# mLSTM gates, row maxima and score banks: one product per gate, maxima spread by selector matmuls, one bank each

**Profiler page.** One profiled execution on the slowest core, in us unless ns is written; L12 is line 12 of the kernel. 1 busy time (PEld: TensorE's weight loads), 2 busy tenths in 40 slices (PEclk: granted clock), 3 DMA queues, 4 the chain that ended last, 5 costly groups with the idle time before them and its releaser, 6 DMA issues.

```text
span 1275.0 us, 15358 instructions
## 1 busy us (share of the span) xinstructions
PE 1144.0 (90%) x5436; PEld 811.5 (64%) x5436; DVE 909.6 (71%) x1849; ACT 497.9 (39%) x962; POOL 337.0 (26%) x311
## 2 busy tenths in 40 slices
PE   5998999999799999987788878777889999999998
PEld 4978999999655554443333433323336887999787
DVE  5985887786779767777677766677756786666544
ACT  3656454445523222222222222221524477555432
POOL 4000000000356544555554445454451000000000
PEclk8999999999899999999999988899999999999999
DMA  9874387677899999999999999999997523355550
GB/s 357 324 300 163 134 314 266 230 314 296 337 420 419 427 426 426 425 427 427 426 426 427 426 427 427 426 427 425 428 422 303 181 99 130 136 181 184 198 198 33
DMA packets 58272, 406.72 MB, mean 319 GB/s; under 512 B 6964, under 2 KB 7172, under 8 KB 9684
## 3 DMA queue, kind: packets, MB, share of 16 engines
q0 software_dynamic: 38752, 273.55, 51.3%
q1 hardware_dynamic: 19444, 132.19, 27.7%
HBM read 404.66 MB, written 1.06 MB: 318 GB/s over the span
## 4 chain that ended last, share of the span: by engine, by line
PE 43%; DMA 30%; DVE 14%; ACT 7%; issue 5%; POOL 1%; SPq 0%; DVEq 0%; POOLq 0%; ACTq 0%
DMA gbuf<-in_peer_uv,ei 19%; PE bank L834 11%; DMA ring<-in_peer_uv,ei 9%; PE bank L486 5%; PE bank L490 5%; PE bank L487 5%; DVE half L1514 4%; ACT half L1046 4%; PE bank L766 3%; PE bank L1020 2%; PE bank L1021 2%; PE bank L1022 2%; DMA ya<-in_weights 1%; DVE gbuf L1976 1%; PE bank L507 1%
## 5 line engine op out<-in xcount | busy, mean ns | idle before, releaser
L834 PE MATMUL bank<-gbuf,dg 128*128 128x512 f32 x540 | 260.0, 626 | 51.9 <-ACT dg L1326 51.8
L1514 DVE TENSOR_TENSOR half<-ring,half 128x1024 fp32r<-128x1024 f32 x175 | 212.7, 1222 | 123.8 <-ACT half L1046 123.5
L834 PEld LDWEIGHTS bank<-gbuf,dg 128*128 128x128 f32 x540 | 105.2, 199 | 194.2 <-issue 121.7
L1976 DVE CUSTOM_DVE_ANT_0 gbuf<-gbuf,h2t 128x1024 f32<-128x1024 f32 x135 | 165.4, 1226 | 80.8 <-DMA gbuf<-in_peer_uv,ei 78.6
L1046 ACT ACTIVATE half<-ring 128x1024 fp32r<-128x1024 f32 x175 | 182.9, 1052 | 102.2 <-PE bank L1022 45.6
L2325 POOL DMA_INDIRECT gbuf<-in_peer_uv,ei x135 | 166.1, 1230 | 182.7 <-PE bank L834 118.1
L834 PE MATMUL bank<-ring,dg 128*128 128x512 f32 x356 | 173.9, 626 | 31.6 <-ACT dg L1326 30.5
L1318 ACT ACTIVATE za<-za 128x4 f32<-128x4 f32 x62 | 12.7, 205 | 398.4 <-DVE za L1976 398.3
L2325 POOL DMA_INDIRECT ring<-in_peer_uv,ei x89 | 108.1, 1214 | 174.0 <-DVE ei L1949 76.4
L834 PEld LDWEIGHTS bank<-ring,dg 128*128 128x128 f32 x356 | 70.3, 201 | 123.6 <-issue 83.2
L1976 DVE CUSTOM_DVE_ANT_0 ring<-ring,h2t 128x1024 f32<-128x1024 f32 x89 | 108.8, 1225 | 55.6 <-DMA ring<-in_peer_uv,ei 55.1
(11 more groups left out here) (434 smaller groups left out, 1916.4 us busy)
## 6 DMA issues: line engine op xcount, KB each, us to landing
ring<-in_weights SPq DMA_DIRECT2D x114, 1024.0 KB, 5.0
gbuf<-in_weights SPq DMA_DIRECT2D x4, 1024.0 KB, 11.2
gbuf<-in_peer_uv,ei POOLq DMA_INDIRECT x135, 22.5
wq_place<-in_weights SPq DMA_DIRECT2D x2, 1024.0 KB, 6.9
bcs<-in_b_ada POOLq DMA_DIRECT2D x3, 512.0 KB, 10.9
ring<-in_peer_uv,ei POOLq DMA_INDIRECT x89
xs<-in_x SPq DMA_DIRECT2D x2, 512.0 KB, 4.3
ya<-in_weights SPq DMA_DIRECT2D x1, 1024.0 KB, 17.0
```

What stands on the lines that cost most here:

```text
L834: r = e.matmul(acc[a][j][:, :], dg[:, i % 4, :], expert_rows(i)[:, 1024 + 512 * j:1536 + 512 * j], start=h == 0 and k == 0, stop=h == 7 an ...
L1514: e.tensor_tensor(l, v, h.bitcast(f32), ALU.subtract).then_inc(*o.inc(s_lov, split(n)))
L1976: e.tensor_tensor_reduce(row, row, h2t[:, ITS[n][0], :], 1.0, 0.0, ALU.mult, ALU.add, za[:, n % 2, i % 16:i % 16 + 1]).then_inc(*o.inc(s_d ...
```

**Old kernel.**

| | before |
|---|---|
| median of 3 runs, us | 1277.42 (1276.76 to 1277.73) |
| profiled execution: time, us | 1276.76 |
| its span, first to last instruction, us | 1275.0 |
| TensorE busy / share of the span | 1144.0 us / 90% |
| VectorE | 909.6 us / 71% |
| ScalarE | 497.9 us / 39% |
| GpSimd | 337.0 us / 26% |
| mean granted TensorE clock | 0.969 |
| chain of waits: TensorE, DMA, VectorE, ScalarE | 43%, 30%, 14%, 7% |

**Reference program.**

```python
    c_gate, b_gate, x_in, q, k, v, o, i_pre, f_pre, ga, gm = jnp.split(h @ w_in, SPLIT_IDX, axis=-1)
    qk = jax.nn.silu(causal_dwconv(jnp.concatenate([q, k], axis=-1), conv_qk_w))
    ig, fg = i_pre + b_igate, f_pre + b_fgate        # 8 heads each
    # per head, with b = cumsum(log_sigmoid(fg)) over time:
    dlog = b[t] - b[s] + ig[s]                       # s <= t, else -inf
    m[t] = max over s of dlog[t, s]
    s_qk = (q @ k.T) * DK ** -0.5 * exp(dlog - m[t])
    h = (s_qk @ v) / max(abs(sum(s_qk)), exp(-m[t]))
```

**Patch.** Five things change together. The gates become two products of 24 matmuls each, input gates and forget gates, so that both lie on partitions 0 to 7 of one bank. The maxima are no longer written to HBM and read back: a selector matmul for each head spreads row `i` of `G[3]` over the partitions of bank 4. Query-key scores then go one head at a time into bank 5, and the outputs of all heads into bank 6. The first four loads of the ada pieces stand one load later in the ring, and their sums, with the splits between them, come on VectorE ahead of the work on the gate rows. On ScalarE the Exp and Ln of the gates come ahead of the Silu of k.

```diff
-    behind = {chunks[at[place] + (0 if step < 4 else 2)][1]: step for step, place in enumerate(ADA_AT)}
+    behind = {chunks[at[place] + 2][1]: step for step, place in enumerate(ADA_AT)}
 ...
-        for k in range(8):
-            e.matmul(gp[:, 0:256], yh[:, k, 0:128], hh[:, k, :], start=k == 0, stop=False)
-            e.matmul(gp[:, 0:256], yh[:, k, 0:128], hl[:, k, :], start=False, stop=False)
-            r = e.matmul(gp[:, 0:256], yl[:, k, 0:128], hh[:, k, :], start=False, stop=k == 7)
+        for g in range(2):
+            c_ = slice(8 * g, 8 * g + 128)
+            for k in range(8):
+                e.matmul(gp[:, 256 * g:256 * g + 256], yh[:, k, c_], hh[:, k, :], start=k == 0, stop=False)
+                e.matmul(gp[:, 256 * g:256 * g + 256], yh[:, k, c_], hl[:, k, :], start=False, stop=False)
+                r = e.matmul(gp[:, 256 * g:256 * g + 256], yl[:, k, c_], hh[:, k, :], start=False, stop=k == 7)
 ...
         def mlstm(i):
-            if i < 8 and i % 2 == 0:
-                two = [bank(5), bank(4)]
+            if i < 8:
+                r0 = 64 * (i % 2)
+                qh, kh = qkT[r0:r0 + 64, i // 2, :], qkT[r0:r0 + 64, 4 + i // 2, :]
+                p1 = bank(4)
+                e.wait_ge(s_gr, 2)
+                e.wait_ge(s_const, 1)
+                e.matmul(p1[:, 0:256], sel[:, i, :], G[3], start=True, stop=True).then_inc(*o.inc(s_mlb, i + 1))
+                frees[4] = ((s_mlW, i + 1),)
+                p2 = bank(5)
                 e.wait_ge(s_silu, 2)
-                (scores of two heads, banks 5 and 4)
+                e.matmul(p2[:, 0:256], kh[:, 0:128], qh, start=True, stop=True)
+                e.matmul(p2[:, 256:384], kh[:, 128:256], qh[:, 128:256], start=True,
+                         stop=True).then_inc(*o.inc(s_mlqk, i + 1))
+                frees[5] = ((s_mlS, i + 1),)
 ...
-                p3 = bank(6 + h % 2)
+                p3 = bank(6)
 ...
-                frees[6 + h % 2] = ((s_hm, h + 1),)
+                frees[6] = ((s_hm, h + 1),)
 ...
         hi(chunk_at["v0", 2])
-        e.wait_ge(s_conv, 8)
-        e.activation(qkT[:, 4:8, :], cg[:, 4:8, :], AF.Silu).then_inc(*o.inc(s_silu, 2))
         e.wait_ge(s_gpre, 2)
         e.activation(G[2], G[2], AF.Exp, scale=-1.0).then_inc(*o.inc(s_gx, 1))
         e.wait_ge(s_gx, 1)
         e.activation(G[2], G[2], AF.Ln, bias=1.0).then_inc(*o.inc(s_gx, 2))
+        e.wait_ge(s_conv, 8)
+        e.activation(qkT[:, 4:8, :], cg[:, 4:8, :], AF.Silu).then_inc(*o.inc(s_silu, 2))
 ...
-        ada_step("v0", 1)
+        for i in range(4):
+            if i:
+                lo(chunk_at["v0", i] + 2)
+            ada_step("v0", i)
         e.wait_ge(s_gx, 2)
 ...
-        lo(chunk_at["v0", 3])
-        ada_step("v0", 3)
-        lo(chunk_at["v1", 0])
-        lo(chunk_at["v1", 1])
 ...
-            W, S, p1, p2 = wbuf[h % 2], sbuf_[h % 2], ya[:, h, :], banks[5 - h % 2]
+            W, S, p1, p2 = wbuf[h % 2], sbuf_[h % 2], banks[4], banks[5]
-            e.wait_ge(s_maxb, 16)
+            e.wait_ge(s_mlb, h + 1)
 ...
+        e.memset(sel[:, :, :], 0.0).then_inc(*o.inc())
+        select(sel[:, :, :], [[-1, 8], [0, 128]], 0, 1, ALU.not_equal, 1.0)
 ...
-        e.wait_ge(s_gr, 2)
-        e.dma_start(max_rows, G[3]).then_inc(s_maxo, 16)
-        e.wait_ge(s_maxo, 16)
-        e.dma_start(ya[:, :, :].rearrange("p h t -> p (h t)"),
-                    max_rows.rearrange("h t -> (h t)").partition_broadcast(128)).then_inc(s_maxb, 16)
```

More of the change, by code:

```diff
@@ L132, in build_program @@
     ctx = ExitStack()
-    max_rows = nc.dram_tensor("max_rows", (8, 256), f32, kind="Internal").ap()
     def sem(name):
@@ L156, in build_program @@
         "x", "params0", "params1", "gate_bias", "w_if", "block_diag", "norm_bcast", "norms2", "out")]
-    s_chunk, s_tr, s_ada0, s_adaR, s_gate, s_mlqk, s_mlo, s_score, s_comb, s_lgt, s_cum, s_val, s_lrug, s_first = [
-        sem("s_" + n) for n in ("chunk", "transposed", "ada0_mm", "ada_mm", "gates_mm", "ml_qk", "ml_out",
+    s_chunk, s_tr, s_ada0, s_adaR, s_gate, s_mlb, s_mlqk, s_mlo, s_score, s_comb, s_lgt, s_cum, s_val, s_lrug, s_first = [
+        sem("s_" + n) for n in ("chunk", "transposed", "ada0_mm", "ada_mm", "gates_mm", "ml_bcast", "ml_qk", "ml_out",
                                 "score_mm", "combine", "logits", "cums", "values", "lru_gates", "first_half")]
@@ L176, in build_program @@
     s_adc = sem("s_last_adc")
-    s_maxo, s_maxb = sem("s_max_out"), sem("s_max_bcast")
     s_pool, s_flp, s_id, s_const, s_wbd, s_iu = [sem("s_" + n) for n in (
@@ L268, in build_program @@
     sm = sb("sm", [128, 160])
-    gb = sb("gb", [40, 2])
+    gb = sb("gb", [8, 2])
     tri = sb("tri", [128, 2, 128])
@@ L300, in build_program @@
     wif = st("wif", [128, 8, 16])
+    sel = st("sel", [8, 8, 128])
     rows0 = st("rows0", [128, 128])
@@ L389, in build_program @@
     G = [gates[:, i, :] for i in range(4)]
-    gate_columns = wif[:, :, :].rearrange("p k (g h) -> p k g h", g=2)
-    def gate_rows(t):
-        return t[:, :, 0:64].rearrange("p k (g h) -> p k g h", g=2)[:, :, :, 0:8]
     acc2 = [scr[:, 0:1024], nb[:, :]]
@@ L617, in mlstm @@
         def mlstm(i):
-            if i < 8 and i % 2 == 0:
-                two = [bank(5), bank(4)]
-                e.wait_ge(s_silu, 2)
[L621 to L628, removed]
+            if i < 8:
[7 more added lines that the diff above has]
+                p2 = bank(5)
+                e.wait_ge(s_silu, 2)
+                e.matmul(p2[:, 0:256], kh[:, 0:128], qh, start=True, stop=True)
+                e.matmul(p2[:, 256:384], kh[:, 128:256], qh[:, 128:256], start=True,
+                         stop=True).then_inc(*o.inc(s_mlqk, i + 1))
+                frees[5] = ((s_mlS, i + 1),)
             if 1 <= i <= 8:
@@ L1124, in scalar_program @@
         e.wait_ge(s_if, 16)
-        e.wait_ge(s_const, 2)
-        e.activation(gate_rows(yh), gate_columns, AF.Copy).then_inc(*o.inc(s_fhi, FHI["wif", 0]))
+        e.activation(yh[:, :, 0:16], wif[:, :, :], AF.Copy).then_inc(*o.inc(s_fhi, FHI["wif", 0]))
         for g in range(8):
@@ L1159, in mlstm_out @@
             for a in range(2):
-                r, num = dn[:, 8 * a + h:8 * a + h + 1], banks[6 + h % 2][:, 129 * a:129 * a + 128]
+                r, num = dn[:, 8 * a + h:8 * a + h + 1], banks[6][:, 129 * a:129 * a + 128]
                 e.activation(hm[:, 8 * a + h, :], num, AF.Copy, scale=r).then_inc(*o.inc())
@@ L1696, in vector_program @@
                 e.wait_ge(s_fhi, FHI["wif", 0])
-                e.tensor_tensor(gate_rows(yl), gate_columns, gate_rows(yh).bitcast(f32), ALU.subtract).then_inc(
+                e.tensor_tensor(yl[:, :, 0:16], wif[:, :, :], yh[:, :, 0:16].bitcast(f32), ALU.subtract).then_inc(
                     *o.inc(s_flp, FLP["wif", 0]))
@@ L1702, in vector_program @@
         e.wait_ge(s_gbias, 32)
-        e.tensor_scalar(G[0], banks[6][0:8, 0:256], gb[0:8, 0:1], None, ALU.add).then_inc(*o.inc())
-        e.tensor_scalar(G[1], banks[6][32:40, 0:256], gb[32:40, 1:2], None, ALU.add).then_inc(*o.inc(s_gpre, 1))
+        e.tensor_scalar(G[0], banks[6][0:8, 0:256], gb[:, 0:1], None, ALU.add).then_inc(*o.inc())
+        e.tensor_scalar(G[1], banks[6][0:8, 256:512], gb[:, 1:2], None, ALU.add).then_inc(*o.inc(s_gpre, 1))
         e.wait_ge(s_gpre, 1)
@@ L1753, in mlstm_den @@
             e2 = emT.rearrange("p (a h) -> p a h", a=2)[:, :, h:h + 1]
-            dd = banks[6 + h % 2][:, 0:258].rearrange("p (a c) -> p a c", a=2)[:, :, 128:129]
+            dd = banks[6][:, 0:258].rearrange("p (a c) -> p a c", a=2)[:, :, 128:129]
             e.wait_ge(s_mlo, h + 1)
@@ L2279, in gpsimd_program @@
         select(mneg[:, :], [[1, 128]], 0, -1, ALU.is_gt, NEG)
-        e.memset(yh[:, :, 0:128].bitcast(f32), 0.0).then_inc(*o.inc())
-        e.memset(yl[:, :, 0:128].bitcast(f32), 0.0).then_inc(*o.inc())
+        e.memset(yh[:, :, 16:136].bitcast(f32), 0.0).then_inc(*o.inc())
+        e.memset(yl[:, :, 16:136].bitcast(f32), 0.0).then_inc(*o.inc())
         e.memset(vx[:, :, :, 128:129], 1.0).then_inc(*o.inc())
         e.dma_start(wif[:, :, :], A["w_if"]).then_inc(s_if, 16)
-        e.dma_start(gb[0:8, 0:1], A["b_igate"].rearrange("a h -> h a")).then_inc(s_gbias, 16)
-        e.dma_start(gb[32:40, 1:2], A["b_fgate"].rearrange("a h -> h a")).then_inc(s_gbias, 16)
+        e.dma_start(gb[:, 0:1], A["b_igate"].rearrange("a h -> h a")).then_inc(s_gbias, 16)
+        e.dma_start(gb[:, 1:2], A["b_fgate"].rearrange("a h -> h a")).then_inc(s_gbias, 16)
         for r0, src in P1:
```

**Predicted.** The prediction took TensorE as the limit up to the c products, a VectorE and ScalarE loop in the heads, then TensorE to the end. It summed 2.9 + 0.6 + 1.9 = 5.4 us, so 1282.8 us, range 1279.5 to 1287.0.

**After the run.** The edit cost 0.51% of the run time.

The changed kernel takes 1283.15 us (median of 5, 1282.04 to 1284.62) against 1276.76 us before: a ratio of 1.0051, 95% interval 1.004 to 1.0063. It is 6.4 us slower. All fifteen executions of the changed kernel lie between 1282.04 and 1285.57 us.

A forecast was written before the change was run, and what follows sets the result against it.

The forecast's parts named there:

- the second gate product: Before the c products: 24 more matmuls on TensorE, which waits for nothing there, delay everything behind by 2.9 us.
- the new order on VectorE and ScalarE: At the splits of v: gate rows behind ada pieces, Exp, Ln and a Silu table reload may delay v1; 0.6 us.
- the selector matmuls and unpaired scores: In the mLSTM heads: eight selector matmuls and unpaired scores fit into TensorE's idle time, at no cost.
- the single output bank: At the last head: its output waits until bank 6 is read out, so the x products start 1.9 us later.
- The rival that would have made the kernel faster: At the first heads: without the 1 MB spread they start some 3 us sooner; about 1276 us, chance of faster 0.07.
- a delay in the mixer not being taken back behind it: From the x products on: TensorE sets the end and nothing is seen that takes the delay back.

**Why the prediction was right in its sum and wrong in its terms.**

The forecast was 1282.8 us, as a sum of 2.9 us for the second gate product, 0.6 us for the new order on VectorE and ScalarE, nothing for the selector matmuls and unpaired scores, and 1.9 us for the single output bank. The kernel took 1283.15 us, 6.4 us more than before. That the sum of 5.4 us came close to this is luck, as its errors cancelled: it lacked some 3.2 us for the selectors and unpaired scores, and had 1.6 us too much for the bank and 0.8 us too much for the gates and the order. It also stood on 1277.42 us for the kernel before, which took 1276.76 us in the comparison. That the kernel would become slower, by more work on TensorE up to the c products and by a delay in the heads, was right.

**The main cause is TensorE's work in the eight mLSTM heads, which the prediction put at zero.** It argued from 26.4 busy us of 30.5 that the extra matmuls would fit into idle time, and did not add them up: in these 30.5 us, six heads, they come to 6.3 us, and 4.1 us were idle. Before, the c product (24 matmuls, 2.88 us), a paired score (0.85 us for two heads) and an output (0.86 us) kept TensorE for 4.17 us of each 5.06 us that VectorE and ScalarE needed. The change adds 0.62 us for a selector and, without the pair, 0.43 us for scores: 5.2 us, over the other engines' 5.06. Over eight heads that is 8 x 1.05 = 8.4 us of work, and only 4.8 us of TensorE's time had been idle between the first c product and the second x product. The trace shows the difference: from the first c product to GpSimd's first gather of expert rows, behind the mixer, the kernel takes 241.88 us in place of 238.38, 3.50 us more, and TensorE's waits list has 0.2 us from there to 300 us. With the gate product and the order put back and the heads left as changed, the kernel still took 1280.62 us against 1276.71, and the trace again had 3.50 us more in this stretch. Two banks in place of one took 0.29 us off it, which leaves about 3.2 us for the selectors and unpaired scores. Taking just these two out again did not bring the time back: TensorE had idle time again and the stretch was 0.94 us shorter in the profile, but the median was 1285.62 us. The maxima then went through HBM, some 12 us later than in the kernel before; that this cost the time is likely, but no profile of a long execution shows it.

Two things made these matmuls dear. First, a selector, whose operands are plain FP32, moves 256 columns in 0.62 us, where each of the 24 matmuls of a product, on operands split into two parts (`float32r` in the kernel), moves 256 in 0.12 us, a factor of about five. The Trainium skill, "FP8 and Floating Point Precision", section "TensorE Precision Notes", says that true FP32 takes four passes through the array. By that rule of the Trainium skill one selector would take 0.48 us, four times 0.12 us, as an estimate; the 0.62 us in this trace are more, and no run here shows what the rest is. Second, the scores of two heads, on rows 0 to 63 and 64 to 127, took 0.63 us together in the chain before, as four records:

```profile
91.03 0.63 PE bank L624 x4
```

They take 0.63 us for each head now, as two ("109.80 0.63 PE bank L624 x2"). The Trainium skill, "TensorEngine Tiling (Array Packing)", section "Key Properties", says that different tiles of the array can run matmuls in parallel; these two times agree with that. How the 3.2 us divide between selectors and unpaired scores was not measured by a run of its own: by the chain's pieces they add 0.62 and 0.43 us a head.

**The single bank cost 0.2 to 0.3 us, not 1.9.** The prediction let the last output, and the x products behind it, wait until the one bank is read out. It followed the bank's reader correctly: the last output does wait until ScalarE has read the bank out, at 135.2 us. But it placed that wait in the old schedule, where TensorE was idle then. In the new one TensorE is still at the first x product until 135.0 us. With two banks again the kernel took 1283.24 us. Only when TensorE was given its idle time back, with the maxima spread through HBM and paired scores but one bank, did it wait for the bank, six times and 5.6 us in all.

**The second gate product and the new order cost 2.68 us together; 3.5 were forecast.** The prediction took the stretch from the gates to c for one in which TensorE has nothing to wait for, so that all added work comes on top. The chain after, from the gates on, in which a Silu table and a late split stand:

```profile
68.88 0.42 ACT gates L1135
69.32 0.96 ACT L1137
70.28 0.33 issue
70.61 0.42 ACT gates L1137
71.05 1.28 ACT L1139
72.34 0.68 ACT qkT L1139
73.02 0.28 issue
73.30 1.05 ACT half L1045
74.38 1.23 DVE half L1512
```

ScalarE now waits for the gates and does Exp, a table load, Ln, another table load of 1.28 us and the Silu before the next split of v, which starts at 73.30 us in place of 69.86. VectorE stands idle for 5.53 us until that split. That mechanism was forecast, but as an addition of 0.6 us to a full 2.9. In fact the two run beside each other. The second product is 2.84 us of work, but in the kernel before v already ran 1.2 us late, and the product covers that: with the old order put back it cost 1.60 us. With one product put back, the order cost 2.09 us, as TensorE then waited 1.0 and 1.7 us for splits of v. In the changed kernel v runs 1.1 us late, about as much as before. Undone alone, the product gave back 0.59 us and the order 1.08; undone together they gave all 2.68 us.

**The rival that would have made the kernel faster did not come about.** It held that the spread of the maxima through HBM delays the first heads. In the kernel before its 1 MB landed at about 84 us, well before its first use at 92.7 us. With the gate product and the order put back but no spread, the c products came 26.80 us after the gates, against 26.82 with it, and VectorE began the first head at 91.8 us against 92.7: at most 1 us sooner, not 3, and TensorE's work set the pace of the heads behind it. The spread held VectorE up only with the new order: with the gate rows stored at 85 instead of 73 us and the heads wholly put back, VectorE waited 3.80 us for it, and the kernel took 1284.45 us. The range, 1279.5 to 1287.0 us, and the chance of 0.80 for slower rested on a delay in the mixer not being taken back behind it, and that held: from the first gather to the end it is 948.7 us before and 948.0 after.

**What to carry to other kernels.**

To say that work fits into an engine's idle time, add up one period of the loop: the engine's pieces by the distance between their starts, against the period that the other engines set. Here 4.17 + 1.05 us against 5.06 us would have told that the loop changes hands, and here that also hid the waits that were visible in the old trace. And when two changes delay the same stretch on different engines, put both back together before judging either: alone each gave 0.6 and 1.1 us here, together 2.7.

**What the runs showed of the hardware.**

The way of 8 KB to HBM and back as 1 MB was not a fixed price. Beside the weight loads GpSimd stood 1.41, 3.26 and 4.01 us for the store in three profiles (issued at 73.2, 85.0 and 85.0 us), and the spread landed 8.9, 7.8 and 9.9 us after its issue. The last two are of kernels with the same transfers in the same order, which differ in the bank of the heads' outputs. What made them differ is not shown, nor that it moves the time: the five executions of these two kernels range over 4.7 us (1281.55 to 1286.29) and 2.5 us (1282.51 to 1285.03), the fifteen of the changed kernel, which has no such transfers, over 3.5 us.
